# Class-ordered queries, one mask table, and low parts ahead of the maximum in two attention stages

## The edit

The dilated queries are copied by GpSimd into a tile QCd in which each class is contiguous, one head ahead, and TensorE loads that tile; a semaphore qc guards it. The row mask and column mask become one table built on the host, and the column pass per head goes. In VectorE's loop, which both kinds of stage share, the low parts of unit u-1 are moved ahead of the maximum of unit u+1.

```diff
-    cmask = np.concatenate([cmask, cmask]).astype(np.float32)
+    cmask = np.concatenate([cmask, cmask])[:, None, None]
...
+    near = np.where(rmask + cmask < 0.0, NEG, 0.0).astype(np.float32)
...
+        QCd = sb("QCd", [P, 2, T, P], F32R, c2)
...
-            Q, KH, KL = (QSn, KHn, KLn) if a.kind == "na" else (QSd, KHd, KLd)
+            KH, KL = (KHn, KLn) if a.kind == "na" else (KHd, KLd)
...
+                if a.kind == "dil" and u % T == 0:
+                    e.wait_ge(s["qc"], a.run * 8 + h + 1)
+                q = QSn[:, h % 2, tok(u % T)] if a.kind == "na" else QCd[:, h % 2, u % T, :]
                 for keys, c in at.keys:
...
-                    e.matmul(to, Q[:, h % 2, at.queries], KH[:, h % 2, keys], start=True, stop=False)
-                    j = e.matmul(to, Q[:, h % 2, at.queries], KL[:, h % 2, keys], start=False, stop=True)
+                    e.matmul(to, q, KH[:, h % 2, keys], start=True, stop=False)
+                    j = e.matmul(to, q, KL[:, h % 2, keys], start=False, stop=True)
...
             for u in range(N_UNITS + 7):
+                if 1 <= u <= N_UNITS:
+                    low(u - 1)
                 if u + 1 < N_UNITS:
                     maxes(u + 1)
-                if 1 <= u <= N_UNITS:
-                    low(u - 1)
                 if u % 4 == 2 and u >= 10:
                     output(u // 4 - 2)
...
-                    nab = NAB[:, h % 2, :].rearrange("p (a b) -> p a b", b=GRID_W)
-                    e.tensor_tensor(nab, nab, rows3(CMK[:], NA_E, GRID_W), ALU.add)
-                    e.drain()
...
+            def queries(h):
+                e.wait_ge(*a.loaded(h))
+                e.tensor_copy(QCd[:, h % 2, :, :].rearrange("p (g c) a -> p g c a", c=4),
+                              QSd[:, h % 2, :].bitcast(F32).rearrange("p (g a c) -> p g c a", a=P, c=4)).then_inc(s["qc"], 1)
+
+            queries(0)
             for t in range(T):
...
+                if t == 3:
+                    queries(h + 1)
                 if t == 7:
                     value_low(e, a, h + 1)
```

More of the change, by code:

```diff
@@ L131, in shape_tables @@
             rmask[a * 64:a * 64 + 64, NA_KIND[t], r0:r0 + WIN_R] = 0.0
+    near = np.where(rmask + cmask < 0.0, NEG, 0.0).astype(np.float32)
     inv = (10000.0 ** (-np.arange(ROPE // 2, dtype=np.float32) / np.float32(ROPE // 2))).astype(np.float32)
     return {
-        "t5_onehot": onehot, "logmult": logmult, "logstep": logstep, "col_mask": cmask,
-        "row_mask": rmask.reshape(P, 3 * NA_KEYS), "inv_freq": np.tile(inv, (P, 1)),
+        "t5_onehot": onehot, "logmult": logmult, "logstep": logstep,
+        "near_mask": near.reshape(P, 3 * NA_KEYS), "inv_freq": np.tile(inv, (P, 1)),
         "eps_sums": np.tile(np.array([Q_LORA * EPS, KV_LORA * EPS, ROPE * EPS] + [NOPE * EPS] * 4 + [ROPE * EPS] * 4 + [4.0 ** -(h + 1) for h in range(H_DIL)], np.float32), (P, 1)),
@@ L274, in build_program @@
         RMK = sb("RMK", [P, 3, NA_KEYS], c=c2)
-        CMK = sb("CMK", [P, GRID_W], c=c2)
         TMPn = sb("TMPn", [P, 256], c=c2)
@@ L338, in build_program @@
         AT = {"diff": {**diff_loop, **sems("diff", "ld0 ld1")}, "na": {**heads_all, **sems("na", loads + " bias")},
-              "dil": {**heads_all, **sems("dil", loads + " bias dist posf")}, "mla": {**heads_all, **sems("mla", loads)}}
+              "dil": {**heads_all, **sems("dil", loads + " bias dist posf qc")}, "mla": {**heads_all, **sems("mla", loads)}}
         out_names = sems("out", "full upd")
@@ L1339, in __init__ @@
                              (slice(NA_START[t] * GRID_W + 512, NA_START[t] * GRID_W + NA_KEYS), 512)]
-                self.queries = tok(t)
                 self.rest = [(slice(512, NA_KEYS), 0)]
@@ L1349, in __init__ @@
                 self.g, self.first, self.width = g, 0, DIL_KEYS
-                self.queries = slice(512 * g + c, 512 * g + 512, 4)
                 if g == 0:
@@ L1831, in na_attention @@
                 e.wait_ge(PRE["bst"], 16 * H_NA)
-                e.dma_start(RMK[:].rearrange("p a b -> p (a b)"), A["row_mask"]).then_inc(s["pos"], 16)
-                e.dma_start(CMK[:], A["col_mask"]).then_inc(s["pos"], 16)
+                e.dma_start(RMK[:].rearrange("p a b -> p (a b)"), A["near_mask"]).then_inc(s["pos"], 16)
             if key == "pool":
@@ L1840, in na_attention @@
                 e.drain()
-                e.wait_ge(s["pos"], 32)
+                e.wait_ge(s["pos"], 16)
             band_heads(who, Heads("na", 0, 0))
```

## The program it belongs to

```python
# neighbourhood: a 16 x 64 grid, each query sees 8 rows x 16 columns around it
s = jnp.einsum('bhrcd,bhrikd->bhrcik', qg, kg) * (d ** -0.5) + bias[None]
s = jnp.where(valid[:, None, :], s, NEG)
pr = jax.nn.softmax(s.reshape(B, H, R, GRID_W, kr * GRID_W), axis=-1)
o = jnp.einsum('bhrcik,bhrikd->bhrcd', pr, vg)

# dilated: three (window, dilation) pairs, mixed by their softmax denominators
DIL_CONFIGS = ((128, 1), (512, 4), (2048, 16))
s = jnp.einsum('brhnid,brhnjd->brhnij', qb, kw) * (Dh ** -0.5)
s = s - slopes[None, None, :, None, None, None] * dist[:, :, None]
s = jnp.where(mask[None, :, None], s, NEG_INF)
p = jnp.exp(s - jnp.max(s, axis=-1, keepdims=True))
```

## Where the time went without the edit

| what | value |
|---|---|
| median of 3 runs | 4520.14 us (4520.09 to 4521.82) |
| the profiled execution | 4525.45 us, span 4523.6 us |
| PE / DVE / ACT / POOL busy | 87% / 49% / 34% / 37% of the span |
| around the neighbourhood stage, 789 to 970 us | PE 146.63, DVE 131.34, ACT 114.40, POOL 129.13 us busy of 181 |
| around the first dilated stage, 1540 to 1760 us | PE 211.90, DVE 131.04, ACT 131.62, POOL 91.75 us busy of 220 |
| around the second dilated stage, 3220 to 3410 us | PE 188.95, DVE 118.85, ACT 114.33, POOL 72.13 us busy of 190 |
| column mask onto the bias, L1592, POOL | 8 times, 2652 ns each (median) |

### Profiler output for the unedited kernel

One profiled execution on the slowest core, in us unless ns is written; L12 is line 12 of the kernel. 1 busy time (PEld: TensorE's weight loads), 2 busy tenths in 40 slices (PEclk: granted clock), 3 DMA queues, 4 the chain that ended last, 5 costly groups with the idle time before them and its releaser, 6 DMA issues.

```text
span 4523.6 us, 53378 instructions
## 1 busy us (share of the span) xinstructions
PE 3936.4 (87%) x19336; PEld 3311.0 (73%) x19336; DVE 2218.5 (49%) x3805; ACT 1522.8 (34%) x2761; POOL 1658.0 (37%) x1369
## 2 busy tenths in 40 slices
PE   2999675788779798996999999689798996999998
PEld 1788565676668697875888888578697875888887
DVE  2444487752366465753444443466465743332333
ACT  2212243641233465651221212233565632122221
POOL 2523023742155441013544444354430014444442
PEclk9999888999889898998999999899898998999999
DMA  6765431531125532212223231145522221111111
GB/s 158 196 180 169 111 92 39 123 100 65 41 94 133 143 75 63 57 43 82 93 80 107 79 103 33 70 116 134 119 56 61 57 80 47 56 47 47 48 46 52
DMA packets 281117, 395.26 MB, mean 87 GB/s; under 512 B 43508, under 2 KB 205428, under 8 KB 280308
## 3 DMA queue, kind: packets, MB, share of 16 engines
q1 hardware_dynamic: 273944, 366.68, 29.2%
q10 hardware_dynamic: 6912, 25.17, 2.0%
HBM read 307.31 MB, written 93.63 MB: 89 GB/s over the span
## 4 chain that ended last, share of the span: by engine, by line
PE 68%; issue 8%; DVE 7%; POOL 5%; DVEq 3%; ACT 3%; DMA 2%; POOLq 2%; SPq 2%; ACTq 0%
PE ps L469 6%; PE ps L470 6%; PE ps L471 6%; PE ps L2181 5%; PE ps L2183 5%; PE ps L2182 5%; PE ps L2197 5%; PE ps L2199 5%; PE ps L2198 5%; PE ps L1703 2%; PE ps L1401 2%; PE ps L1402 2%; POOL rs L795 2%; PE ps L1411 1%; DVEq L1219 1%
## 5 line engine op out<-in xcount | busy, mean ns | idle before, releaser
L418 POOL TENSOR_TENSOR WL<-RAW,WH 128x1024 fp32r<-128x1024 f32 x226 | 556.7, 2476 | 694.4 <-ACT WH L400 684.4
L469 PE MATMUL ps<-WH,XTh 128*128 128x512 f32 (+1 forms) x1536 | 618.5, 403 | 73.4 <-issue 36.4
L470 PE MATMUL ps<-WH,XTl 128*128 128x512 f32 (+1 forms) x1536 | 605.5, 394 | 0.0
L471 PE MATMUL ps<-WL,XTh 128*128 128x512 f32 (+1 forms) x1536 | 605.5, 394 | 0.0
L400 ACT ACTIVATE WH<-RAW 128x1024 fp32r<-128x1024 f32 x226 | 233.8, 1058 | 794.3 <-PE ps L2199 347.2
L2217 DVE TENSOR_TENSOR X<-ps,X 128x512 f32<-128x512 f32 x512 | 349.2, 689 | 253.8 <-PE ps L2199 252.9
L2197 PE MATMUL ps<-WH,Hh 128*128 128x512 f32 x1024 | 401.3, 392 | 4.2 <-DVE X L2217 3.0
L2181 PE MATMUL ps<-XTh,WH 128*128 128x512 f32 x1024 | 400.2, 391 | 1.2 <-issue 1.2
L2183 PE MATMUL ps<-XTh,WL 128*128 128x512 f32 x1024 | 398.9, 390 | 0.0
L2182 PE MATMUL ps<-XTl,WH 128*128 128x512 f32 x1024 | 398.8, 390 | 0.0
L2199 PE MATMUL ps<-WL,Hh 128*128 128x512 f32 x1024 | 398.6, 389 | 0.0
(11 more groups left out here) (260 smaller groups left out, 8163.3 us busy)
## 6 DMA issues: line engine op xcount, KB each, us to landing
RAW<-w_all SPq DMA_DIRECT2D x232, 512.0 KB, 3.6
WM<-w_mod ACTq DMA_DIRECT2D x48, 512.0 KB, 4.2
WM<-w_mod SPq DMA_DIRECT2D x48, 512.0 KB, 3.8
X<-x SPq DMA_DIRECT2D x2, 4096.0 KB, 13.7
X_d<-X SPq DMA_DIRECT2D x2, 4096.0 KB, 13.8
QSd<-QA_d SPq DMA_DIRECT2D x16, 512.0 KB, 3.7
KHd<-KA_d SPq DMA_DIRECT2D x32, 256.0 KB, 5.6
KLd<-KA_d SPq DMA_DIRECT2D x32, 256.0 KB, 6.1
```

The costliest lines, as they stand in the source:

```text
L418: e.tensor_tensor(w_low(n), w_raw(n), w_high(n).bitcast(F32), ALU.subtract).then_inc(w_ready, 1)
L469: e.matmul(bank, a, w, start=(kc == 0), stop=False)
L470: e.matmul(bank, b, w, start=False, stop=False)
L471: j = e.matmul(bank, a, l, start=False, stop=(kc == K - 1))
```

## Expected

The prediction took a ring through VectorE and ScalarE to bound each unit: +53 us neighbourhood, +90 us dilated and perhaps 2 us a stage of delay, near +145 us, giving 4665 us, 4595 to 4730 in 8 of 10 cases.

## Timing with the edit

Change in run time: +3.0%.

The changed kernel takes 4657.62 us (median of 4 runs, 4656.72 to 4658.67) against 4520.11 us before: ratio 1.0303, 95% interval 1.0286 to 1.0321. It is 137.5 us slower. In the profiled executions the span went from 4523.6 to 4655.5 us.

A forecast was written before the change was run, and what follows sets the result against it.

The forecast's parts named there:

- the order on VectorE: VectorE's loop, all three stages: the next maximum now waits for the low parts, losing a unit of lead; said to decide.
- a ring through VectorE and ScalarE: Every unit: maximum, exponential, high part, low parts, next maximum wait on each other once per unit, together 3.55 us.
- One turn of the ring: Dilated unit: steps of 1.0, 0.86, 0.58, 0.69 and 0.42 us from maximum to next maximum, together 3.55 us.
- ScalarE's output and value copies: ScalarE's order: these copies stand in the ring too and add an estimated 0.2 us.
- the sum: Whole kernel: +53 us, +90 us and perhaps 2 us a stage of delayed start, near +145 us.
- The neighbourhood stage: Its 64 units: 174 us before would become 64 x 3.55 = 227 us, so +53 us.
- The plain turn there: Neighbourhood stage: its narrower unit needs about 3.35 us for the steps from one maximum to the next.
- The dilated stages: Their 128 units: about 390 us before would become 128 x 3.75 = 480 us, so +90 us.
- the second dilated stage: Before the change: TensorE sets the pace at about 2.9 us a unit, against near 3.2 in the first.
- GpSimd's first query copy: Start of a stage: GpSimd's first copy of queries delays it by perhaps 2 us a stage.
- The other side: VectorE's low parts run in its idle time, the ring doesn't bind, query and mask savings show: 4425 us; faster 0.08.
- six query loads: TensorE, each dilated unit: loads of 329 ns against 188 ns contiguous; class order takes off some 0.65 us.

## Afterwards

### Why the prediction was right, and which steps missed

The forecast was 4665 us, slower by about 145; measured were 4657.62 us, slower by 137.5. The main cause is the one it named, the order on VectorE. ScalarE takes the exponential of unit u+1 ahead of the high parts of unit u. With the low parts of u put ahead of the maximum of u+2, five things stand in one line: the maximum of u+1, its exponential, the high parts of u, the low parts of u, and the next maximum. This line closes on itself once per unit, a ring through VectorE and ScalarE, and a unit costs its sum and what else passes through it: 3.56 us in place of 2.62 in the neighbourhood stage, 3.82 and 3.83 in place of 3.19 in the dilated ones. The kernel before with that order alone took 4655.44 us; the changed kernel with the old order took 4438.16 us, against 4523.04 us for the kernel before beside them.

The links between the engines are semaphores, and the rest is each engine's order. The Trainium skill, page "PSUM — Partial Sum Buffer", section "Engine vs sequencer instructions", says that the queues of ScalarE and VectorE are strictly first in, first out. The trace agrees: ScalarE idled 1.63 us, until 1673.59 us, for a maximum. The high part of the unit before stood behind that exponential in its order. TensorE's transposes for it had ended at 1671.91 us, and still it began only at 1674.46 us, behind the exponential.

Point by point:

- One turn of the ring, from a maximum to the next, was put at 3.55 us for a dilated unit; starts in the trace give 3.35 us. Most of the difference lies in the low parts, which were added up by their lengths of 0.69 and 0.42 us: the second started 0.61 us after the first and the next maximum 0.33 us after that, since an operation begins before the end of the one ahead of it on its engine.
- ScalarE's output and value copies were given 0.2 us a unit. In a turn with the output copy 3.84 us were measured, 0.49 more; with all these copies ahead of the exponential the kernel took 4614.14 us, 43.5 us less over 192 units, or 0.23 us a unit.
- What the sum did not have is a turn that passes through TensorE: with its granted clock at half, TensorE's transposes, scores and values take so long that ScalarE's second high part waits for them. Five such turns of 5.19 to 5.56 us, at granted clocks of 0.50 to 0.55, stand in the first dilated stage. With the copies and the stage's first turn they bring the mean from the plain 3.35 up to 3.82 us, where 3.75 was forecast. That this makes up for the turn that was put too long is luck.
- The neighbourhood stage was to lose 53 us: its units took 59.1 us longer, and it started 9.0 us earlier, which the sum had not counted. Its unit of 3.56 us was forecast as 3.55, which is luck too. The plain turn there, given 3.35 us, took 3.13 (maxima at 798.42 and 801.55 us), and two things were not in the sum. VectorE's product for the output stretches some turns (1.72 us of it between maxima at 898.36 and 902.51 us, 4.15 us apart), and some pass through TensorE (4.83 us between 821.55 and 826.38 us).
- The dilated stages were to lose 90 us and lost 80.1. One step failed here: the second dilated stage was put at 2.9 us a unit before the change, but its first exponential stands at 3200.3 us and its last at 3401.1, and its unit was 3.19 us like that of the first. Before, the two stages took 402 us (from 390 forecast), after it 482 (480 forecast).
- GpSimd's first query copy was to delay a dilated stage by perhaps 2 us: the first exponentials of the two came 1.2 and 4.9 us later than the stages before them account for.
- The other side, had the ring not bound, was put at 4425 us. With the old order on VectorE and the rest of the change, 4438.16 us were measured, a gain of 84.9 us. The neighbourhood stage, where the mask is all that then differs, was 19.6 us shorter from the first exponential to the last, and the two dilated stages 28.8 and 28.7 us. A dilated unit came down by 0.46 us, where six query loads, each 0.14 us shorter, were to give an estimated 0.65.

### What to carry to other kernels

Where several engines walk the same units with fixed orders, write the orders side by side and follow each wait back by one unit: a loop that closes within one unit costs its sum of latencies each time. Here VectorE and ScalarE set the pace of the first dilated stage while busy 121.98 and 124.00 of 241 us. Moving an operation ahead of another on the same engine makes the second wait for all that the first waits for, and takes away the lead that it had. A change of three parts is best timed part by part: here one part lost 219 us beside two that gained 85 us.

### What the runs showed of the hardware

A load of 128 query columns with a step of four f32 took 329 ns (median) where a contiguous copy of the same queries took 192 ns, in a stage with TensorE's granted clock at 0.97 before and at 0.97 with the old order and contiguous queries. The Trainium skill, page "SBUF — State Buffer", section "Door 1: The DMA port swizzle", says that SBUF has lines of 16 bytes and that each access which crosses to a new line pays; with a step of four f32 every element does. The two medians agree with that, though no run here tried another step. The same note gives 4 fp32 as how far a step is free; at a step of four the load was 1.7 times as long here, and the measurement decides.

Quicker loads went with a lower clock: with the low parts ahead of the maximum on VectorE in both kernels, the dilated stages had a granted clock of 0.91 and 0.94 with the query loads of 329 ns and of 0.82 and 0.81 with those of 192 ns, and the units were no shorter for the quick loads (3.82 and 3.83 us against 3.72 and 3.67). In the neighbourhood stage, whose query loads are alike in the two, the clock was 0.83 and 0.82.

TensorE's clock moves within a stage: in the same stage of the changed kernel the same sequence of matmuls stood in a turn of 3.35 us at a granted clock of 1.00 and in one of 5.37 us at 0.50.
